# Scaling of the next tile ahead of the eviction of this one, and constant products at the start

### What is the reference?

```python
def rms_norm(x, g):
    xf = x.astype(jnp.float32)
    y = xf * lax.rsqrt(jnp.mean(xf * xf, axis=-1, keepdims=True) + RMS_EPS)
    return (y * g.astype(jnp.float32)).astype(x.dtype)
...
    h = rms_norm(x, norm_g)
    proj = h @ w_in                                                     # (B, L, D_IN)
    ...
    u, g_pool, q, k, v, g_na = jnp.split(proj, splits, axis=-1)
    pool_out = pool_mixer(u, w_pool, pool_scale) * jax.nn.silu(g_pool)
    ...
    na_out = neighborhood_attention(q.reshape(shp), k.reshape(shp), v.reshape(shp),
                                    rpb, meta_bias) * jax.nn.silu(g_na)
    return x + jnp.concatenate([pool_out, na_out], axis=-1) @ w_out
```

### Which lines change?

The tile `Vs3` is filled whole with 2.0 where only its column of ones' place was set. `p1_warm(n)` makes n products of 128 x 128 by 512 elements from that tile into the last PSUM bank; nothing reads them. Forty stand ahead of the first transposes, six behind the transposes of each tile of chunk 0, six behind its last eviction, and five in each of the first three tiles of chunk 1. In both chunks the front of tile j + 1 is placed ahead of the eviction of tile j.

```diff
-                for i in range(4):
+                S.op('vector', lambda e: e.memset(Vs[3][:], 2.0), writes=[('Vs', 3)])
+                for i in range(3):
                     S.op('vector', lambda e, i=i: e.memset(Vs[i][:, :, 64:65], 2.0), writes=[('Vs', i)])
...
                 for i in range(4):
                     p1_weight(i)
+                def p1_warm(n):
+
+                    for _ in range(n):
+                        S.op('tensor', lambda e: e.matmul(banks[7][:, 0:512], Vs[3][:].rearrange('p a b -> p (a b)')[:, 0:128],
+                                                                   Vs[3][:].rearrange('p a b -> p (a b)')[:, 0:512], start=True, stop=True),
+                             reads=[('Vs', 3)], writes=[PS(7)])
+
+                p1_warm(40)
+                p1_front(0, 0)
                 for j in range(4):
-                    p1_front(0, j)
                     p1_T(0, j)
+                    p1_warm(6)
+                    if j < 3:
+                        p1_front(0, j + 1)
                     p1_HTevac(0, j)
+                p1_warm(6)
...
                     p1_K(0, [2 * j, 2 * j + 1])
+                p1_front(1, 0)
                 for j in range(4):
-                    p1_front(1, j)
                     p1_T(1, j)
+                    if j < 3:
+                        p1_front(1, j + 1)
+                        p1_warm(5)
                     p1_HTevac(1, j)
                     p1_wcast(4 + j)
                 p1_keep(1)
```

### What does the profiler show before the change?

One profiled execution on the slowest core, in us unless ns is written; L12 is line 12 of the kernel. 1 busy time (PEld: TensorE's weight loads), 2 busy tenths in 40 slices (PEclk: granted clock), 3 DMA queues, 4 the chain that ended last, 5 costly groups with the idle time before them and its releaser, 6 DMA issues.

```text
span 1799.1 us, 39823 instructions; the slowest of 8 cores (1787.5 to 1799.1 us)
## 1 busy us (share of the span) xinstructions
PE 1711.1 (95%) x14216; PEld 891.3 (50%) x14216; DVE 998.5 (55%) x1893; ACT 823.5 (46%) x1231; POOL 107.7 (6%) x185
## 2 busy tenths in 40 slices
PE   4799999999999999998999999999999999999998
PEld 1344544444455554554555555444444444444443
DVE  2354534442465675665677775555665566546654
ACT  2346676331366764676666772332332233332332
POOL 1011021111000000000000010000000000000000
PEclk9899999999999999999999999999999999999999
DMA  9579788654545575576534457443144313441321
GB/s 264 199 222 282 230 238 247 196 160 153 161 124 154 147 201 143 143 182 163 128 115 125 149 159 252 170 170 121 58 162 170 146 56 139 170 158 65 118 94 59
DMA packets 111303, 287.64 MB, mean 160 GB/s; under 512 B 11203, under 2 KB 33219, under 8 KB 102535
## 3 DMA queue, kind: packets, MB, share of 16 engines
q1 hardware_dynamic: 66743, 169.45, 29.1%
q0 software_dynamic: 35152, 92.51, 18.4%
q10 hardware_dynamic: 9216, 23.14, 4.4%
HBM read 205.91 MB, written 100.90 MB: 171 GB/s over the span
## 4 chain that ended last, share of the span: by engine, by line
PE 85%; DMA 5%; ACT 3%; issue 3%; DVE 2%; SPq 1%; ACTq 0%; DVEq 0%; POOL 0%; POOLq 0%
PE bankpair L426 18%; PE bankpair L577 9%; PE bankpair L368 9%; PE bankpair L395 9%; PE bankpair L864 9%; PE bankpair L609 9%; PE bankpair L883 7%; PE bankpair L989 4%; PE bankpair L958 4%; DMA u_s<-sb_Us 2%; ACT sb_PT L964 2%; PE bankpair L556 1%; PE bankpair L977 1%; PE bankpair L356 1%; PE bankpair L401 1%
## 5 line engine op out<-in xcount | busy, mean ns | idle before, releaser
L964 ACT ACTIVATE sb_PT<-bankpair 128x1024 bf16<-128x1024 f32 (+1 forms) x368 | 318.6, 922 | 168.8 <-PE bankpair L958 83.1
L426 PE MATMUL bankpair<-sb_Wo,sb_MIX 128*128 128x512 bf16 x1536 | 333.5, 379 | 0.0
L970 DVE TENSOR_TENSOR sb_PT<-sb_PT,sb_FT 128x1024 bf16<-128x1024 bf16 (+1 forms) x264 | 175.2, 667 | 119.3 <-ACT sb_PT L964 117.7
L426 PEld LDWEIGHTS bankpair<-sb_Wo,sb_MIX 128*128 128x128 bf16 x1536 | 149.8, 98 | 178.4
L883 PE MATMUL bankpair<-sb_Wz,sb_HT 128*128 128x512 bf16 x768 | 201.8, 386 | 12.7 <-ACT sb_Us L215 10.7
L577 PE MATMUL bankpair<-sb_HT,sb_Wk 128*128 128x512 bf16 (+1 forms) x832 | 192.1, 386 | 8.0 <-DVE sb_Wk L213 4.3
L864 PE MATMUL bankpair<-sb_HT,sb_Wq 128*128 128x512 bf16 x768 | 191.7, 380 | 0.2
L609 PE MATMUL bankpair<-sb_Wv,sb_HT 128*128 128x512 bf16 x816 | 184.0, 379 | 0.0
L368 PE MATMUL bankpair<-sb_HT,sb_Wg 128*128 128x512 bf16 x768 | 182.6, 381 | 0.0
L395 PE MATMUL bankpair<-sb_HT,sb_Wg 128*128 128x512 bf16 x768 | 181.4, 379 | 0.0
L432 ACT ACTIVATE sb_junk<-sb_Y 128x1024 bf16<-128x1024 f32 x48 | 50.7, 1056 | 265.4 <-DVE sb_Y L429 265.4
(11 more groups left out here) (100 smaller groups left out, 1767.4 us busy)
## 6 DMA issues: line engine op xcount, KB each, us to landing
sb_X<-xall SPq DMA_DIRECT2D x51, 512.0 KB, 6.2
sb_XR<-xall SPq DMA_DIRECT2D x48, 512.0 KB, 6.0
y<-sb_O POOLq DMA_DIRECT2D x48, 512.0 KB, 5.2
sb_HT<-hT_s SPq DMA_DIRECT2D x23, 1024.0 KB, 8.5
sb_KR<-kT_s SPq DMA_DIRECT2D x14, 1024.0 KB, 8.0
sb_UW<-u_s SPq DMA_DIRECT2D x54, 256.0 KB, 10.0
kT_s<-sb_KTs POOLq DMA_DIRECT2D x13, 1024.0 KB, 8.5
v_s<-sb_Vs POOLq DMA_DIRECT2D x49, 260.0 KB, 3.5
```

The costliest lines, as they stand in the source:

```text
L426: S.op('tensor', lambda e, po=po, kc=kc, cg=cg, j=j: e.matmul(banks[po][:, :], MIX[:, kc, j * 128:(j + 1) * 128], Wo[kc // 4][:, kc % 4, c ...
L964: S.op('scalar', lambda e: e.activation(out=PT[ps][0:nk, bi, :, 0:n].rearrange('p (a b) q -> p a b q', a=2), in_=bank2[sp][0:nk, :].rearra ...
L970: S.op('vector', lambda e: e.tensor_tensor(out=PT[ps][0:nk, bi, :, 0:n], in0=PT[ps][0:nk, bi, :, 0:n], in1=bl['E'](hs), op=ALU.mult), read ...
```

### How long did it take before?

| quantity | before |
|---|---|
| median of 3 runs | 1808.1 us (1802.81 to 2061.82) |
| the profiled execution: time, span of its slowest core | 1800.71 us, 1799.1 us |
| TensorE products busy | 1711.1 us (95% of the span) |
| VectorE, ScalarE, GpSimd busy | 998.5, 823.5, 107.7 us (55%, 46%, 6%) |
| TensorE in the chain of waits that ended last | 85% of the span |
| TensorE busy in 0 to 20, 20 to 40, 40 to 60, 60 to 80 us | 2.55, 13.23, 9.54, 16.11 us |
| TensorE busy in 80 to 100 us | 20.00 us |
| mean granted clock in 20 to 40, 40 to 60, 60 to 80 us | 0.91, 0.78, 0.79 |

### What did the forecast say?

TensorE was taken to set the end, through when chunk 1's key products begin and how fast the first run. Terms of plus 8.5, minus 4.9, 2.6, 1.7, 1.1 and 0.8 sum to minus 2.6 from 1805.5: 1803 us, range 1792 to 1814.

### Faster or slower?

Run time stayed within half a per cent, down by 0.41%.

| | before | after |
|---|---|---|
| median of 20 runs | 1804.4 us | 1797.1 us |
| ratio, with its 95% interval | | 0.9959 (0.9950 to 0.9969) |
| the profiled execution's slowest core | 1799.1 us | 1794.8 us |
| TensorE busy in 0 to 20, 20 to 40, 40 to 60, 60 to 80 us | 2.55, 13.23, 9.54, 16.11 | 11.09, 16.28, 11.82, 18.66 |
| granted clock in 20 to 40, 40 to 60, 60 to 80 us | 0.91, 0.78, 0.79 | 1.00, 1.00, 0.83 |

Timed again later, in rounds shared with one other kernel, the change had a ratio of 0.9976 (0.9956 to 0.9996). The gain is thus 0.2 to 0.4%, 4 to 7 us. The medians are of all runs; the ratios leave out the runs in which the cores of a die were disturbed and ran at a lower granted clock.

What follows compares the result with a forecast made beforehand.

Steps and rivals of the forecast that it cites:

- the gain in chunk 1: Chunk 1, 13.9 us before: minus 1.1 us only, as weight casts stand between tiles and evictions also wait for the next scaling.
- The forty products delay the start: Ahead of chunk 0: forty warming products start near 9.9 us, take 11.2 us and move the first transposes by plus 8.5.
- the strongest objection: During the forty products the clock does not rise: 15.6 us, faster key products do not come, 1812 us; no separate chance.
- The tiles of chunk 0: Four tiles of chunk 0, scaling done ahead and transposes fast: 3.23 us each becomes 2.0, minus 4.9 us.
- The key products of chunk 0: Chunk 0's key products at the fast pace: 6.22 us becomes 3.6 (minus 2.6), the next 5.30 becomes 3.6 (minus 1.7).
- The key products of chunk 1: Chunk 1's 64 key products, 15.41 us before, lose some slow ones: minus 0.8 us.

### Why was the prediction right, and in which terms it was off?

The forecast was 1803 us, 2.6 us less than before, by a sum of terms for the start of the kernel; the measured change is 7.3 us less (ratio 0.9959), and 0.9976, or 4.3 us less, in a second measurement. The direction and the range held, but the range, 1792 to 1814 us, was wide enough to hold the time before as well. The sum of the terms met the profiled core, 2.7 us at the start of the values against 2.6 forecast, and that was luck: its errors cancelled in pairs. On the mean of the eight cores the same stages gave 4.0 us. The term that was mis-sized is the gain in chunk 1, forecast at 1.1 us and measured at 2.8 on the profiled core and 2.9 on the mean.

**The main cause.** The kernel got faster because in chunk 1 the scaling of the next tile no longer waits for the eviction of this one. With that order alone and no constant products the kernel took 0.9978 (0.9963 to 0.9992) of the time before, and the value products, from which on TensorE of the profiled core is busy without a gap to 160 us, began 2.7 us earlier on the mean of the eight cores, out of 4.0 us for the whole change. Chunk 1 shrank from 14.3 to 11.7 us. With the constant products alone the time was 0.9992 (0.9978 to 1.0005) and the values began 0.2 us earlier. The remaining 1.3 us are what the products add on top of the order at that place; in the time of the kernel it does not show, since the order alone took 0.9978 and the whole change 0.9959 and 0.9976, with intervals that overlap. The waits of the kernel before and of the kernel after, in 44 to 66 us, show the link that was cut (who waited, for whom; us in total, times, longest):

```profile
PE bankpair L556 <- DVE sb_XN L547: 10.7, 4, 3.5
```

```profile
PE bankpair L557 <- DVE sb_HT L565: 3.9, 3, 1.7
PE bankpair L557 <- DVE sb_XN L548: 2.0, 1, 2.0
```

Before, TensorE waited 10.7 us for scaled tiles in chunk 1; after, 2.0 us for the first of them and 3.9 us for evictions, with the constant products in part of the gaps. With the order alone, where nothing fills the gaps, the four waits of TensorE for tiles on that kernel's slowest core were 1.95, 1.71, 2.21 and 2.18 us, 8.1 in all: 2.6 us less than before, which is the gain.

**The forty products delay the start: right in sign, a little too high.** I had the first transposes 8.5 us later; they came 6.7 us later on the profiled core and 8.0 us on the mean. The forty took 10.5 us instead of the forecast 11.2, and began at 8.91 us instead of 9.9, as the identity landed 1.2 us earlier in this execution than in the one before. The forecast put thirteen of them at the slow pace without a row for that number; in this trace nine stand 0.43 us apart and the other 31 0.216 us. In two other kernels the same forty took 10.57 and 11.66 us. That the clock would rise during them held, so the strongest objection, 15.6 us at the slow pace and 1812 us, fell.

**The tiles of chunk 0: minus 4.9 forecast, minus 3.6 measured on the profiled core, minus 4.8 on the mean.** From the first transposes to the key products it was 12.92 us before and 9.37 us after on that core. The forecast left out that twelve constant products, six behind the last tile and six more, stand between the last transposes and the key products; the last eviction ended at 27.6 us, and the key products began at 28.61. Nor did it see that the first weight part limits this stage. Before the change the key products of chunk 0 waited last for the cast of that part on seven of the eight cores, and only on the profiled one for the last eviction. With the order alone the last eviction ended at 21.2 us, and TensorE then waited idle, 7.06 us in all, for a part that landed near 24.8 us. So a gain in chunk 0 was worth nothing by itself here, and of the 8 us by which the forty delay the transposes only 3 are left at the key products (27.9 against 24.7).

**The key products of chunk 0: minus 2.6 and minus 1.7 forecast, and both measured so** (6.22 to 3.62 us, 5.30 to 3.61). Here the constant products do what they are for. Without the forty, and with all others kept, TensorE became fast early but stood idle for 5.46 us before these products; the granted clock was 0.66 in 25 to 38 us, and the two groups took 5.84 and 5.27 us. The key products then began 3.0 us earlier on the mean, and the transposes behind them at the same time (49.6 against 49.5). The forty thus cost 3 us and give back about 3, which fits that the kernel without them took 0.9987 (0.9974 to 1.0000) where the change took 0.9976 (0.9956 to 0.9996) in the same rounds. The Trainium skill, TensorE: Matmul & The Clock Gate, section Part 1: The HAM clock gate, says that "the default state is throttled, and activity releases the throttle". By that rule products whose results nobody reads should serve as well as real ones, and these traces agree: behind them the real products took 3.62 us where they had taken 6.22.

**Chunk 1: minus 1.1 forecast, minus 2.8 measured on the profiled core, minus 2.9 on the mean. This is the term that was mis-sized.** It went from 13.9 to 11.08 us on the profiled core. The forecast let the weight casts and the wait of an eviction for the next scaling take nearly all of the gain. They take some, but not that much: with the four casts moved behind the key products chunk 1 took 8.7 us instead of 11.4 (mean of the cores; 11.0 in the second execution of the change), so they cost 2.3 to 2.7 us, and the order still won 2.6 to 2.9 us with them in place. How they hold the tiles stands in the trace after the change:

```profile
48.65 1.04 ACT L539 ACTIVATE sb_junk<-sb_X 128x1024 bf16<-128x1024 f32 x1
50.25 1.90 ACT L215 CAST sb_Wv<-sb_WS 128x2048 bf16<-128x2048 f32 x1
52.05 1.05 ACT L539 ACTIVATE sb_junk<-sb_X 128x1024 bf16<-128x1024 f32 x1
53.49 1.04 ACT L539 ACTIVATE sb_junk<-sb_X 128x1024 bf16<-128x1024 f32 x1
53.95 0.75 DVE L548 TENSOR_SCALAR sb_XN<-sb_X,sb_rstd 128x1024 bf16<-128x1024 f32 x1
54.62 1.22 DVE L565 TENSOR_TENSOR sb_HT<-bankpair,sb_gTs 128x1024 bf16<-128x1024 f32 x1
55.76 1.22 DVE L213 CAST sb_Wv<-sb_WS 128x2048 bf16<-128x2048 f32 x1
57.15 0.75 DVE L548 TENSOR_SCALAR sb_XN<-sb_X,sb_rstd 128x1024 bf16<-128x1024 f32 x1
```

The first cast stands on ScalarE between the squares of the second and the third tile; the scaling of the third waits for its square, and the eviction of the second, now behind that scaling, starts only at 54.62 us. The second cast stands on VectorE ahead of the last scaling. By this trace it is the 1.90 and 1.22 us of these casts that the tiles wait for, and on five of the eight cores another 0.3 to 0.9 us in which the first one waited for its weight part. The long waits for weight parts, 4.74 us of ScalarE before its second cast (59.75 us) and 4.14 us of VectorE before the one at 65.33 us, came behind the last square and behind the last eviction, and held no tile. The Trainium skill says of ScalarE and VectorE, in TensorE: Matmul & The Clock Gate, section Architectural detail, that they are strict FIFO, while TensorE's queue can pull weight loads ahead; the traces agree, since in none of them does the square of a tile or a scaling pass a cast that stands ahead of it.

**The key products of chunk 1: minus 0.8 forecast, plus 1.3 measured** on the profiled core (15.41 to 16.75 us), and no change on the mean (15.5 us in both). The forecast took it that some of the slow ones would become fast. The constant products held the clock inside the chunk (0.95 granted in 50 to 61.3 us, 0.51 before in 51 to 65.4), where TensorE has little to do, and it fell just as the key products began (0.63 in 61.3 to 69 us). With the casts out of the way the gaps were shorter, the clock stayed at 1.00, and the 64 products took 13.99 us.

**How the errors cancelled.** On the profiled core the delay by the forty was put 1.8 us too high and the gain in chunk 0 1.3 us too high; the gain in chunk 1 was put 1.7 us too low and that of its key products 2.1 us too high. Together that left 2.7 us measured against 2.6. On the mean of the cores the terms came out at plus 8.0, minus 4.8, minus 4.3 (the key products of chunk 0), minus 2.9 and nothing: minus 4.0 us.

**What came behind 80 us.** On the profiled core 0.9 us more came in 155 to 170 us. The windows of that stretch, first of the kernel before, then of the kernel after (busy us of PE, PEld, DVE, ACT, POOL with counts; granted clock; DMA share; GB/s):

```profile
155.00:170.00 15.00, 14.06 (x73) 6.47 (x71) 6.59 (x10) 10.36 (x15) 1.62 (x3) 1.00 1.01 302
```

```profile
155.00:170.00 15.00, 15.00 (x83) 7.30 (x82) 7.21 (x12) 10.52 (x17) 2.14 (x4) 1.00 0.95 317
```

TensorE was idle for 0.94 us before and not at all after. The chain of waits before led from there back to a load of a table for ScalarE:

```profile
138.78 15.79 DMA sb_STG<-ft
```

That this wait did not recur after the change was seen in one execution of each and was not tested.

**Left open.** The traces account for 4.0 us at the start of the values and 4.5 us in the mean span (2.3 in the second execution of the change). The second measurement (4.3 us) agrees with that, the first (7.3 us) gave more. Behind the values the cores scatter far beyond this: from the kernel before to the kernel after, the span of core 6 went from 1796.6 to 1783.2 us and that of core 7 from 1788.2 to 1790.6, though on every core the values began earlier, by 2.4 to 6.4 us. No instruction was changed there, and the metric takes the slowest core. Whether the excess of the first measurement is such scatter or an effect of the changed start on later stages was not settled. Likewise the measurements of the kernel with the casts moved and of the change (0.9958 on one chip; 0.9959 and 0.9976 for the change, the second on another chip) don't tell their times apart, though the values began 3.8 us earlier with the casts moved. The lead of that kernel over the one before the change was 7.8 us at the first values, 6.2 at the last values, 4.5 at the last phase and 4.2 in the mean span; where it was lost was not settled.

### What carries over to other kernels?

When each tile goes through several engines in turn, put the next tile's stage ahead of this tile's on the engine that does both; it gave 2.7 of the 4.0 us here at the start of the stage that follows. Look next at what else stands in those engines' programs between the tiles: two casts of 1.90 and 1.22 us held the next tiles, and moving all four was worth another 3.8 us at the start of the stage behind, though none of it could be seen in the time of the whole kernel. Filler products helped here where real ones followed at once, and waits of 2.15 us between the real ones did no harm; a wait of 5.46 us for a load behind the fillers took the fast pace away again, and ahead of data that was on time they delayed the data's own work, by 8.0 us here, of which 3 were left at the next stage. A sum of terms read from one core can meet that core by luck; the mean of the cores showed which term was off.

### What was not expected of the hardware?

- The granted clock in the profile can say 1.00 where the products run at the slow pace. After the change it says 1.00 for the whole stretch of the forty, 8.9 to 19.4 us, though the first nine stand 0.43 us apart. In the kernel before, the row of the windows for its first key products is this; 6.22 us for 16 products is 0.39 us each, against 0.226 at the fast pace:

```profile
25.40:32.00 6.60, 6.22 (x16) 2.10 (x16) 0.12 (x1) 0.59 (x1) 0.56 (x1) 1.00 1.03 358
```

- A faster chunk 0 came with a later second weight part. Where the store of chunk 0's `HT` was issued at 20.7 to 21.0 us (the kernel with the order alone, and twice the one without the forty), that part landed at 28.8, 28.9 and 30.1 us on the mean of the cores; before, with the store at 23.8 us, at 26.9; in the kernels with the forty, with the store at 27.3 to 29.7 us, at 27.1 to 27.6. That the 1 MB store delays the load fits the numbers, but it was not tested.
- The clock after the change fell at the end of chunk 1, in which 5.66 us of products and transposes were spread over 11.3 us, and held where the same work stood in 8.8 us.
